# Reordering ScalarE, VectorE and GpSimd work among the B and C projections of a bidirectional SSD layer

**Profile.** How to read it: one execution, slowest core, us unless ns; L and a number is a source line. 1 busy time by engine, 2 the same in 40 slices (tenths; PEclk the granted TensorE clock), 3 DMA queues, 4 the chain that set the end, 5 groups by cost and what they waited for, 6 DMA issues and landing times.

```text
span 2224.7 us, 29502 instructions
## 1 busy us (share of the span) xinstructions
PE 2177.6 (98%) x9954; PEld 1796.8 (81%) x9954; DVE 1350.2 (61%) x1565; ACT 1135.5 (51%) x1500; POOL 236.3 (11%) x183
## 2 busy tenths in 40 slices
PE   9999999999999999999999999989999999999997
PEld 7778888888887788888888888877888888888886
DVE  6768877858868664454454644685554544545546
ACT  5567757747665544344344444435353443443543
POOL 0023322313302200000000000171000000000001
PEclk9999999999999999999999999999999999999999
DMA  7588895897866665555555645446555555555553
GB/s 270 203 224 237 228 275 176 233 261 207 231 192 222 227 205 174 189 189 189 189 189 189 206 171 189 163 133 229 194 189 188 192 186 188 189 185 192 189 189 114
DMA packets 246928, 443.90 MB, mean 200 GB/s; under 512 B 14032, under 2 KB 49008, under 8 KB 245184
## 3 DMA queue, kind: packets, MB, share of 16 engines
q1 hardware_dynamic: 206608, 397.52, 53.0%
q0 software_dynamic: 35632, 28.65, 7.4%
q10 hardware_dynamic: 4608, 16.78, 1.9%
HBM read 440.67 MB, written 2.23 MB: 199 GB/s over the span
## 4 chain that ended last, share of the span: by engine, by line
PE 82%; DVE 8%; DMA 5%; ACT 3%; issue 2%; POOL 0%; DVEq 0%; ACTq 0%; SPq 0%
PE acc L327 26%; PE acc L329 26%; PE acc L328 26%; DMA raw<-in_in_proj 4%; DVE wlo L989 3%; PE tb L430 1%; DVE area_b L1059 1%; ACT whi L645 1%; DMA raw<-in_out_proj 1%; PE sbk L466 1%; PE sbk L476 0%; ACT area_d L699 0%; DVE x L1212 0%; DVE x L1407 0%; DVE xTl L1009 0%
## 5 line engine op out<-in xcount | busy, mean ns | idle before, releaser
L989 DVE TENSOR_TENSOR wlo<-raw,whi 128x1024 fp32r<-128x1024 f32 x746 | 900.3, 1252 | 427.3 <-ACT whi L645 419.8
L645 ACT CAST whi<-raw 128x1024 fp32r<-128x1024 f32 x746 | 767.3, 1053 | 571.4 <-PE acc L329 380.5
L327 PE MATMUL acc<-whi,xTl 128*128 128x512 f32 x1696 | 674.7, 398 | 9.8 <-DVE wlo L989 8.9
L329 PE MATMUL acc<-wlo,xTh 128*128 128x512 f32 x1696 | 662.6, 391 | 0.0
L328 PE MATMUL acc<-whi,xTh 128*128 128x512 f32 x1696 | 662.0, 390 | 0.0
L327 PE MATMUL acc<-whi,hTl 128*128 128x512 f32 x1280 | 505.6, 395 | 2.7 <-DVE hTl L1067 2.4
L329 PE MATMUL acc<-wlo,hTh 128*128 128x512 f32 x1280 | 498.6, 390 | 0.0
L328 PE MATMUL acc<-whi,hTh 128*128 128x512 f32 x1280 | 497.9, 389 | 0.0
L327 PEld LDWEIGHTS acc<-whi,xTl 128*128 128x128 f32 x1696 | 319.8, 189 | 79.1 <-issue 10.4
L329 PEld LDWEIGHTS acc<-wlo,xTh 128*128 128x128 f32 x1696 | 319.5, 188 | 67.7
L328 PEld LDWEIGHTS acc<-whi,xTh 128*128 128x128 f32 x1696 | 320.2, 189 | 66.0 <-issue 1.9
(11 more groups left out here) (155 smaller groups left out, 1038.7 us busy)
## 6 DMA issues: line engine op xcount, KB each, us to landing
raw<-in_w SPq DMA_DIRECT2D x512, 512.0 KB, 4.8
raw<-in_in_proj SPq DMA_DIRECT2D x162, 512.0 KB, 5.1
raw<-in_out_proj SPq DMA_DIRECT2D x64, 512.0 KB, 6.8
spare<-in_masks ACTq DMA_DIRECT2D x16, 512.0 KB, 7.2
spare<-f_scratch POOLq DMA_DIRECT2D x32, 256.0 KB, 16.3
area_d<-in_masks ACTq DMA_DIRECT2D x8, 512.0 KB, 5.7
area_c<-in_masks ACTq DMA_DIRECT2D x8, 512.0 KB, 7.5
area_d<-f_scratch POOLq DMA_DIRECT2D x16, 256.0 KB, 7.4
```

Of the source, the lines that this page charges most:

```text
L327: pe.matmul(dst, lhs[1][:, kt, rows(t)], hi, start=first and i == 0, stop=False)
L329: mm = pe.matmul(dst, lhs[0][:, kt, rows(t)], lo, start=False, stop=end)
L645: act.copy(whi[:, s.slot(RING)], raw[:, r]).then_inc(hi_ready, 1)
L989: dve.tensor_tensor(wlo[:, slot], raw[:, r], whi[:, slot].bitcast(F32), ALU.subtract).then_inc(lo_ready, 1)
```

**Timings so far.**

| | before |
|---|---|
| median of 3 runs | 2227.88 us (2226.39 to 2230.1) |
| profiled execution, its own time | 2226.35 us |
| span of its profile | 2224.7 us |
| TensorE (PE) busy | 2177.6 us, 98% |
| VectorE (DVE) busy | 1350.2 us, 61% |
| ScalarE (ACT) busy | 1135.5 us, 51% |
| GpSimd (POOL) busy | 236.3 us, 11% |
| mean DMA rate | 200 GB/s |

**Computes.**

```python
zxbcdt = u @ in_proj                       # 256 x 2048 by 2048 x 10368
z = zxbcdt[..., :D_INNER]
xbc = zxbcdt[..., D_INNER:D_INNER + D_XBC]
dt_raw = zxbcdt[..., D_INNER + D_XBC:]
xbc = jax.nn.silu(centred_depthwise_conv(xbc, conv_w, conv_b))
...
dt = jax.nn.softplus(dt_raw + dt_bias)     # two directions, 64 heads each
A = -jnp.exp(a_log)
...
a_cs = jnp.cumsum(dt * A, axis=2)          # within chunks of 128
decay = jnp.exp(jnp.where(mask, a_cs_l - a_cs_s, -jnp.inf))
...
x = layer_norm(DEEPNORM_ALPHA * x + mix, ln_mix_g[i], ln_mix_b[i])
```

**Patch.** On ScalarE silu of a group moves from ahead of the next four casts to behind them, dt's steps from behind the first group's four casts to ahead of them (on VectorE dt's steps move likewise ahead of four subtractions), three mask tiles are loaded in group 2 and the fourth in group 3 in place of all four late in group 3, and the two halves of x are scaled at the ends of groups 2 and 3 in place of group 4. GpSimd adds the rows to three mask tiles before it waits for the transposed columns of dt, and to unit 2 last.

```diff
@@ ScalarE, narrow_group(k, q, s)
                 def after(n):
                     if n == 0:
                         cvin_fill(Pos(k - 1))
-                        silu_cv(Pos(k - 1), area_a[:, (k - 1) * CT * T:k * CT * T].rearrange("p (g t) -> p g t", g=CT))
-                    if n == 1 and k == 4:
-                        scale_x(0)
-                    if n == 2:
+                    if n == 1:
                         if k == 1:
                             dt_steps(0)
-                        if k == 4:
-                            scale_x(1)
+                        if k == 2:
+                            for u in (0, 1, 3):
+                                load_mask(act, u)
+                        if k == 3:
+                            act.wait_ge(col_done, 1)
+                            act.wait_ge(f_saved, 16)
+                            load_mask(act, 2)
+                    if n == 2:
+                        silu_cv(Pos(k - 1), area_a[:, (k - 1) * CT * T:k * CT * T].rearrange("p (g t) -> p g t", g=CT))
                         pj_evac(q, s + 8, 0)
                     if n == 3:
                         if k == 2:
                             dt_steps(2)
-                        if k == 3:
-                            act.wait_ge(col_done, 1)
-                            act.wait_ge(f_saved, 16)
-                            for u in range(4):
-                                load_mask(act, u)
                         pj_evac(q, s + 8, 1)
+                        if k in (2, 3):
+                            scale_x(k - 2)
                 blocks(s, 2, 4, after, done=4)
                 for i in range(4):
                     split_hi(s + (12 + i))
@@ VectorE, narrow_group(k, s)
                 def after(n):
                     if n == 0:
                         convolve(Pos(k - 1), Pos(CH_B + CT * (k - 1)))
-                    if n == 2 and k == 1:
+                    if n == 1 and k == 1:
                         dve.wait_ge(acc_free[Q_DT % 2][0], 2)
                         dt_steps(0)
                 blocks(s, 2, 4, after, done=4)
@@ GpSimd
-            def prepare(g):
-
-                for u in range(4):
+            def prepare(g, units=range(4)):
+
+                for u in units:
                     pool.wait_ge(mask_in[u], (g + 1).times(16).n)
                     add_f(pool, g, u)
 
             pool.wait_ge(f_ready, 4)
             pool.dma_start(fscr, dtw[:, 3, :]).then_inc(f_saved, 16)
             pool.wait_ge(f_saved, 16)
+            prepare(Pos(0), (0, 1, 3, 2))
             pool.wait_ge(col_done, 1)
-            prepare(Pos(0))
             pool.wait_ge(cv_silu, 4)
             head_group(Pos(0))
```

**Forecast.** The prediction took TensorE, busy for 98% of the span, to bound the kernel. Gains of 4.5 + 1.5 + 0.4 = 6.4 us gave 2221.5 us, 8 times in 10 between 2218.0 and 2226.0.

**After the run.** Run time stayed within half a per cent, down by 0.42%.

| | before | after |
|---|---|---|
| median (5 runs each) | 2227.88 us | 2218.40 us (2216.93 to 2220.76) |
| ratio, 95% interval | | 0.9958 (0.9943 to 0.9973) |
| profiled execution, its own time | 2226.35 us | 2218.4 us |
| span of its profile | 2224.7 us | 2216.7 us |
| TensorE busy | 2177.6 us | 2176.2 us |

The kernel after is faster by 9.5 us in the medians, 0.42%. The two profiled spans differ by 8.0 us. TensorE's busy time falls by 1.4 of the 8.0 us, so most of the gain is waiting.

A forecast was written before the change was run, and what follows sets the result against it.

The forecast's parts named there:

- The z group's wait: TensorE's 4.5 us wait for the z group's first low half: some 0.5 us left by reordered casts, whole wait gone with masks.
- the sooner convolution: VectorE's convolution ahead of the z group: earlier masks and row adds should let the last weight casts, so it, come sooner.
- The clock behind the wait: Behind the 4.5 us wait the granted clock averages 0.93 over 24 us, about 1.7 us; counted as 1.5 us gain.
- The second group: 3.7 us wait for ScalarE's copy from PSUM stays nearly whole; TensorE waits earlier for the first cast, gains 0.4 us.
- The two waits that the prediction counted: TensorE's waits inside B and C groups before 184 us: 4.5 us on low-half weights, 3.7 us for a projection in PSUM.
- The other way that the prediction named: Low halves and loads held back behind dt's steps: some 7 us more waiting in the second group, gain spent, 2228.5 us.
- the later stages: Stages after these groups, taken as TensorE-bound, should keep the summed gain of 6.4 us.

**Why the prediction was right, and what it left out.**

The prediction was a faster kernel, 2221.5 us, between 2218.0 and 2226.0; the kernel after took 2218.40 us. The main cause of the measured gain is the one it named: TensorE's wait of 4.49 us for the first low half of the z group's weights is gone, and with it a stretch at half clock behind it. That moved the transposes inside the z group from 143.60 to 137.16 us, 6.44 us of the 8.0 us by which the two profiled executions differ (9.5 us in the medians).

**The z group's wait: right in its size, with one source unseen.** The prediction said that with the casts ahead of silu and scaling some 0.5 us would be left, and none with a convolution that also comes sooner. With group 4's new order alone the wait measured 0.51 us; with all parts it is gone, the convolution ending at 127.12 us in place of 132.57 us. The prediction put the sooner convolution down to the masks alone; the runs show a second source. Three parts make the convolution or the subtraction sooner: earlier masks, silu behind the casts in groups 1 to 3, and the new order in group 4. With masks and group 4's order as before and silu moved only in groups 1 to 3 (dt's steps moved too), the wait stayed away as well: the convolution ended at 127.52 us, with the weights asked for 4.1 us sooner than before, two loads of them ahead of the masks.

**Why the masks mattered at all.** With the masks alone put back into group 3, and all else as after, the convolution ended at 129.76 us in place of 127.12. The DMA view of the stretch from 104 to 126 us (issues, KB each, median us from issue to landing) gives 7.7 us for the weights of the kernel before and 5.4 us for those of the kernel after. Before:

```profile
raw<-in_in_proj SPq DMA_DIRECT2D x8, 512.0 KB, 7.7
```

After:

```profile
raw<-in_in_proj SPq DMA_DIRECT2D x8, 512.0 KB, 5.4
```

With the masks alone put back:

```profile
raw<-in_in_proj SPq DMA_DIRECT2D x8, 512.0 KB, 7.4
```

The four masks (512 KB each) go out on ScalarE's queue and the weights on SyncE's; with late masks GpSimd's eight row adds (256 KB each) fall into that stretch too, where the kernel after has two. The runs move loads and adds together, so what each costs is not shown. The Trainium skill ("DMA: Bandwidth & Descriptors", section "Queues, rings and completion order") says that these two queues feed the same DMA engines; the landing times above agree with that.

**The clock behind the wait: right, a little small.** The prediction counted 1.5 us. 6.44 us less the wait of 4.49 us and the 0.07 us already gained in the second group leave 1.88 us; a mean clock of 0.55 over 3.40 us accounts for 0.45 x 3.4 = 1.5 us of it. Kernel before, the stretch behind the wait (PEclk is the third figure from the end; 1.00 is 2.4 GHz, 0.50 is 1.2 GHz):

```profile
138.80:142.20 3.40, 3.40 (x10) 2.66 (x9) 2.26 (x2) 3.40 (x5) 0.00 (x0) 0.55 0.95 312
```

The Trainium skill ("TensorE: Matmul & The Clock Gate", "Part 1: The HAM clock gate (the "warmup" mystery)") says that the chip sets this clock by how busy the engine has been; the stretch at 0.55 right behind 4.49 us of idling agrees.

**The second group: right that nearly nothing comes of it.** The prediction gave it 0.4 us (its own times for the copies, 67.52 and 67.2 us, differ by 0.3); from the first transposes to those of the second group it takes 30.33 us in place of 30.56, 0.23 us less, in an execution whose first convolution ended 1.8 us later than in the trace before. As the first transposes came 0.16 us later, 0.07 us is left. (The two waits that the prediction counted are those behind 28 us; group B0 has one of 2.84 us ahead of that, at 9.12 us, which the change does not touch.) As it said, a wait for the first cast (2.60 us) took the place of the wait for the copies (3.67 us, now 0.59). With dt's steps put back behind the splits and all else as after, the ratio to before was 0.9956 (0.9939 to 0.9973), against 0.9958: dt's move is worth nothing that shows within these intervals. What the prediction did not count: with silu behind them, dt's steps need no table load ahead of them (1.28 us at 58.17 us in the kernel before) and take 8.0 us on ScalarE, 53.26 to 61.28 us, in place of 9.3. The other way that the prediction named, low halves held back behind dt's steps and 7 us more of waiting in the second group, did not come.

**What the later stages add: the step that was mis-sized.** The prediction took the later stages as carrying the gain along unchanged. They added 2.6 us: between the z group and 390 us TensorE's lead (by how much sooner it starts the same instruction) grew from 6.44 to 9.03 us, in steps where it meets the copies of x: by 0.33 us at the first, and by 0.8 and 1.5 us at the two where the kernel before waits and the kernel after does not:

```profile
217.58 1.08 PE L466 MATMUL sbk<-area_b,area_d 128*128 128x64 f32 x8 [0.55 <-ACT area_b L737]
271.63 1.08 PE L466 MATMUL sbk<-area_b,area_d 128*128 128x64 f32 x8 [1.27 <-ACT area_b L737]
```

They then took back 1.0 us: behind a wait of 2.35 us for the MLP's `hTl` that both kernels have, the clock fell in the profile after and not in that before. The windows, before:

```profile
699.00:703.00 4.00, 4.00 (x18) 3.25 (x18) 3.10 (x4) 0.20 (x1) 0.00 (x0) 1.00 1.01 418
```

After:

```profile
690.00:694.00 4.00, 4.00 (x11) 3.13 (x11) 2.02 (x2) 0.34 (x1) 0.00 (x0) 0.57 1.01 418
```

So the profiled spans differ by 8.0 us. The 1.5 us from there to the medians is that the profiled execution of the kernel before, 2226.35 us, lies 1.5 us under its own median, while that of the kernel after lies on its median; the runs spread over 3.7 us before and 3.8 us after.

**What the prediction did not see: a second wait right behind the first.** The parts look redundant for the first wait, and yet each of the first three lines below gave at most half of the gain of 0.42%. In the table, silu stands for silu behind the casts, dt for dt's steps ahead of them, masks for the early masks, and scaling for the scaling of x in groups 2 and 3:

| what was changed in the kernel before | ratio to before | waits in the z group's chain, profiled execution |
|---|---|---|
| group 4's order and scaling alone | 0.9986 | 0.51, then 1.99 us and half clock |
| masks alone | 0.9979 | none with TensorE 4.28 us late, then 1.92 us and a lower clock |
| dt, and silu in groups 1 to 3 | 0.9980 | none, then 1.67 us |
| dt, silu in groups 1 to 3, masks | 0.9981 | none, then 1.55 us |
| dt, silu in all groups, scaling | 0.9968 | none, then 0.31 and 1.93 us and half clock |
| silu in all groups, scaling, masks | 0.9956 | none |
| all | 0.9958 | none |

Once TensorE no longer stops for the first low half, it reaches the transposes and products of the x group 6 us sooner, and there waits for the silu of that group's convolution or for the copies of x, 1.6 to 2.0 us. Only with early masks and with group 4's casts ahead of silu and scaling is the chain of convolution, silu and copies far enough ahead that this wait goes too: the copies of x start at 154.71 us in the kernel after, at 157.51 us with early masks but group 4's order as before, and at 158.98 us with late masks but the new order. That the differences between the middle lines of the table come from this wait and its clock alone is not shown, and the fifth line speaks against it: with a longer second wait and a fallen clock it still gained more than the fourth. Each trace is one execution; that of the masks alone was the slowest of its nine, and that of the fourth line the fastest of its ten.

**What to carry to other kernels.**

On an engine that works in program order, put what the bounding engine asks for next (here casts of weights) ahead of what is needed later (silu, scaling), and send loads that can go early away from the stretch where weights are short; the time a raw buffer is freed decides when the next load starts, so an order changed two groups earlier can end a wait. Before counting a wait's whole length as gain, look for the next wait on the same engine that the first one hides: three changes that each ended or shortened the wait of 4.5 us in their traces brought 3.3 to 4.4 us each, and the full 9.5 us came only with the wait behind it ended as well. And count the stretch at half clock behind a wait with it: here 1.5 to 1.9 us on 4.5 us.

**What the runs showed of the hardware that was not expected.**

Whether the clock falls behind a wait is not settled by the wait's length. Behind 2.85 us it fell (0.58 from 68 to 72 us, with dt's steps put back). Behind 3.67 us in the kernel before it stayed full (1.00 from 69 to 88 us), and behind 3.67 us at the same place it fell when only group 4's order, which comes later, had been changed (0.74 from 68 to 72 us). Behind the same 2.35 us it stayed full in one profile and fell in the other.

A load of ScalarE's function table cost 1.28 us where the engine had work on both sides (casts over at 65.19 us, silu from 66.50 us) and nothing where it lay in idle time, as at 43.16 us in the kernel before, 8 us ahead of the silu that it served. Kernel before:

```profile
43.16 1.28 ACT L691 ACT_TABLE_LOAD   x1
51.10 1.06 ACT L691 ACTIVATE area_a<-area_b 128x1024 f32<-128x1024 f32 x1 [6.65 <-DVE area_b L1059]
```

The Trainium skill ("ScalarE: Activation LUTs", "What ACT_TABLE_LOAD costs") gives about 1.28 us for the load, which agrees, and 1.38 us more for a drain, for which the gap of 1.31 us has no room: here the measurement decides.
